# Four input projections of a decoder step with the weights held in TensorE and the tokens moving

**Profiler page.** One profiled execution on the slowest core, in us unless ns is written; L12 is line 12 of the kernel. 1 busy time (PEld: TensorE's weight loads), 2 busy tenths in 40 slices (PEclk: granted clock), 3 DMA queues, 4 the chain that ended last, 5 costly groups with the idle time before them and its releaser, 6 DMA issues.

```text
span 1188.1 us, 14251 instructions
## 1 busy us (share of the span) xinstructions
PE 1125.9 (95%) x5980; PEld 553.3 (47%) x5980; DVE 472.4 (40%) x976; ACT 186.9 (16%) x400; POOL 51.8 (4%) x65
## 2 busy tenths in 40 slices
PE   7999999999999998999998999999999999869984
PEld 5334343444444455777776673333333333333331
DVE  5000167499476552111124465233333333312342
ACT  2102332101222343000023331000000000000010
POOL 0000200100000023000000000000000000000001
PEclk9999999999999999999999999999999999979997
DMA  9833743655343277654456559999999999999996
GB/s 299 305 121 109 197 137 121 235 177 177 106 140 111 75 316 283 259 147 142 142 177 269 228 218 378 390 423 427 426 427 427 425 426 428 428 425 427 427 426 235
DMA packets 71757, 327.77 MB, mean 276 GB/s; under 512 B 14314, under 2 KB 18186, under 8 KB 55212
## 3 DMA queue, kind: packets, MB, share of 16 engines
q1 hardware_dynamic: 55536, 282.65, 60.9%
q0 software_dynamic: 8176, 37.22, 8.2%
q10 hardware_dynamic: 7980, 6.99, 2.4%
HBM read 318.45 MB, written 11.02 MB: 277 GB/s over the span
## 4 chain that ended last, share of the span: by engine, by line
PE 83%; DVE 8%; DMA 5%; ACT 2%; issue 1%; POOL 0%; SPq 0%; DVEq 0%; POOLq 0%; ACTq 0%
PE PS L760 21%; PE PS L1096 16%; PE PS L1375 13%; PE PS L1453 7%; PE PS L1334 5%; PE PS L733 3%; DMA ring<-in_w_up 3%; PE PS L1382 2%; DVE X L2174 2%; DVE top L2173 2%; PE PS L1438 1%; PE PS L1338 1%; PE PS L1446 1%; DMA ring<-in_cache_v,ids 1%; DMA out<-X 1%
## 5 line engine op out<-in xcount | busy, mean ns | idle before, releaser
L760 PE MATMUL PS<-ring,NC 128*128 128x512 f32 x704 | 320.8, 597 | 0.0
L760 PEld LDWEIGHTS PS<-ring,NC 128*128 128x128 f32 x704 | 127.4, 190 | 142.1 <-issue 139.7
L1096 PE MATMUL PS<-NC,ring 128*128 128x288 f32 x768 | 189.9, 407 | 1.6 <-DVE X L2331 0.5
L1375 PE MATMUL PS<-ring,NC 128*64 128x512 f32 x560 | 163.7, 605 | 7.4 <-DMA ring<-in_w_up 7.4
L1096 PEld LDWEIGHTS PS<-NC,ring 128*128 128x128 f32 x768 | 144.6, 190 | 42.3 <-issue 1.7
L2526 DVE TENSOR_TENSOR X<-X,PS 128x1024 f32<-128x1024 f32 x56 | 68.4, 1221 | 125.4 <-PE PS L1334 125.3
L1375 PEld LDWEIGHTS PS<-ring,NC 128*64 128x64 f32 x560 | 46.2, 138 | 101.2 <-issue 100.3
L1334 PE MATMUL PS<-XNN,NC 64*128 64x512 f32 x224 | 63.4, 643 | 2.8 <-DVE X L2526 1.3
L2014 ACT ACTIVATE NC<-PS,small 64x512 f32<-64x512 f32 x11 | 7.5, 680 | 289.1 <-PE PS L1375 255.0
L2331 DVE TENSOR_TENSOR X<-X,PS 128x288 f32<-128x288 f32 x16 | 7.3, 454 | 113.9 <-PE PS L1096 113.9
L2211 DVE SCALAR_TENSOR_TENSOR X<-XNN,wiP,X 128x128 f32<-128x128 f32 (+1 forms) x32 | 13.4, 418 | 82.8 <-ACT XNN L1740 82.0
(11 more groups left out here) (474 smaller groups left out, 1176.5 us busy)
## 6 DMA issues: line engine op xcount, KB each, us to landing
ring<-in_w_gate SPq DMA_DIRECT2D x27, 2048.0 KB, 19.4
ring<-in_w_up SPq DMA_DIRECT2D x21, 2048.0 KB, 15.4
ring<-in_w_in SPq DMA_DIRECT2D x36, 1024.0 KB, 5.0
ring<-in_w_down SPq DMA_DIRECT2D x14, 2048.0 KB, 18.1
ring<-in_w_out SPq DMA_DIRECT2D x16, 1024.0 KB, 5.1
nine<-in_w_down SPq DMA_DIRECT2D x6, 2048.0 KB, 21.6
NC<-in_w_up SPq DMA_DIRECT2D x5, 2048.0 KB, 18.4
XNN<-in_w_gate SPq DMA_DIRECT2D x5, 2048.0 KB, 19.4
```

The costliest lines, as they stand in the source:

```text
L760: last = mm(acc(n, t)[:, 0:width], lhs[:, kt, t * 128:(t + 1) * 128], slot(m)[:, k, 0:width], start=kt == 0, stop=kt == KT - 1)
L1096: last = mm(PS[:, j, 0:NT], slot(m)[:, k, 128 * j:128 * j + 128], src[:, kt, :], start=kt == 0, stop=kt == width * 4 - 1)
L1375: last = mm(PS[64 * half:64 * half + 64, 2, :], x[:, kt % 8, kt // 8, :], weights[half][:, kt % 8, :], start=kt == 0, stop=kt == KT - 1)
```

**Old kernel.**

| | before |
|---|---|
| time, median of 3 | 1191.45 us |
| span of the profiled execution | 1188.1 us |
| PE busy | 1125.9 us (95%) |
| PE weight load busy | 553.3 us (47%) |
| DVE busy | 472.4 us (40%) |
| ACT busy | 186.9 us (16%) |
| PE busy between 40 and 400 us | 359.3 us |
| PE busy between 400 and 440, 440 and 480 us | 36.89 us, 36.49 us |
| bytes moved, mean rate | 327.77 MB, 276 GB/s |
| share of the chain that ended last: PE, DVE, DMA | 83%, 8%, 5% |

**Task.**

```python
def project_mixer(n, w_in, ...):                 # n: normed tokens, 2048 wide
    p = n @ w_in                                 # 4688 columns, in chunks of 512
    a_u, a_v, b_q, b_k, b_v, i_q, i_k, i_w = split(p)
    u  = gelu(a_u)                               # chunks 0 and 1 (1024 columns)
    vn = rms_norm(gelu(a_v) by groups of 128)    # chunks 2 and 3
    qi = i_q                                     # chunks 7 and 8: 16 heads x 64
    ...
a_out = u * (einsum('gts,bnsgc->bntgc', tril(a_ws), vn) + a_b[g, t])   # 8 groups g, 128 positions t
b_out = sparse attention of q over the keys that an indexer (qi, wi, ki) picks
h = h + concat(a_out, b_out) @ w_out             # then cross-attention into memory, then 16 experts
```

**Patch.** Items 1, 2, 10 and 11 are computed the other way round: a 128x128 block of weights is stationary, and all 288 tokens move, so that one item is four tiles of 128 channels by 288 tokens, in four PSUM banks. ACT copies the tiles (through Gelu for u) to where the transposed form stood before. The folds, the transposes and the row transposes of these four items are gone. The spatial products are turned as well, so that they come out with channels on the partitions; the bias, which is then along the free dimension, is added by DVE from a table that is spread to all partitions by one DMA. The product u times mixed v is written straight to `mixT`. `first_keys` (transposes of the first three gathered key blocks) uses banks 3 and 5, `norm_item(11)` stands behind `lay_keys(3)` on DVE, and the counters of semaphores are renamed.

```diff
+        TURNED = [n for n in range(N_OUT) if ITEMS[n][:2] in {("in", 7), ("in", 8), ("in", 0), ("in", 1)}]
+        TILE_BANKS = {1: (3, 4, 5, 1), 2: (0, 2, 1, 5), 10: (0, 1, 2, 3), 11: (4, 0, 1, 2)}
...
-        INSIDE[3, 3] = [("row", 1)]
...
-        AFTER[N_OUT - 1] = [("probs", 15), ("first_keys", 0), ("item", N_OUT - 2), ("first_keys", 1), ("row", N_OUT - 2), ("value", 15), ("item", N_OUT - 1), ("row", N_OUT - 1)]
-        FOLDED = [n for n in range(NITEM) if ITEMS[n][0] == "in"]
+        AFTER[N_OUT - 1] = [("first_keys", 0), ("probs", 15), ("first_keys", 1), ("value", 15), ("first_keys", 2)]
+        FOLDED = [n for n in range(NITEM) if ITEMS[n][0] == "in" and n not in TURNED]
...
+            def turned_products(n):
+                if n >= 2:
+                    pe.wait_ge(S("acc_out"), n - 1)
+                for q in range(4):
+                    m = ring_n[0]
+                    pe.wait_ge(S(f"ring_in{m % NSLOT}"), 16 * (m // NSLOT))
+                    if n == 1:
+                        pe.wait_ge(S("n_laid"), 4 * q + 4)
+                    for j in range(4):
+                        if q == 0:
...
+                            if n == 11 and j:
+                                pe.wait_ge(S("tile_out"), tiles_out(10, j - 1))
+                        for k in range(4):
+                            kt = 4 * q + k
+                            last = mm(PS[:, TILE_BANKS[n][j], 0:NT], slot(m)[:, k, 128 * j:128 * j + 128], nT[:, kt, :],
+                                      start=kt == 0, stop=kt == KT - 1)
...
+                        for what, i in INSIDE.get((n, 4 * q + j), []):
+                            inside[what](i)
...
             def first_keys(b):
                 pe.wait_ge(S("acc_out"), N_OUT - 1)
+                pe.wait_ge(S("own_added"), 16)
...
-                            last = tr(PS[:, g % 2, i * 128:i * 128 + 128], keys_raw(b)[:, 4 * half + i, c, :], ident)
+                            last = tr(PS[:, 3 + 2 * (g % 2), i * 128:i * 128 + 128], keys_raw(b)[:, 4 * half + i, c, :], ident)
...
-                        last = mm(bank[:, i * 256:i * 256 + 256], wsT[:, g, :], vn[:, :, g * 128:g * 128 + 128],
-                                  start=True, stop=True)
+                        for t in range(2):
+                            last = mm(bank[:, i * 256 + t * 128:i * 256 + t * 128 + 128], vn[:, t, g * 128:g * 128 + 128], wsT[:, g, :],
+                                      start=True, stop=True)
...
+            def evacuate_tile(n, j):
...
+                if c >= 7:
+                    A(qiT[:, 4 * (c - 7) + j, :], PS[:, bank, 0:T], ACT.Copy)
+                    last = A(natS[:, b * 128 + R * j:b * 128 + R * j + R], PS[:, bank, T:NT], ACT.Copy)
+                else:
+                    last = A(mixT[:, 4 * c + j, :], PS[:, bank, 0:NT], ACT.Gelu)
+                last.then_inc(S("tile_out" if j < 3 else "acc_out"), 1)
...
-                    own(TT(nat[:, b, :, :], nat[:, b, :, :], vn[:, :, c * 512:c * 512 + 512], ALU.mult))
-                    TT(row, row, vnS[:, c, :], ALU.mult).then_inc(S("normed"), 1)
+                    dve.wait_ge(S("wsn_in"), 32)
+                    x = vn[:, :, c * 512:c * 512 + 512].rearrange("p t (g k) -> p t g k", g=4)
+                    rows = row_of(c).rearrange("p (g b q) -> p g b q", g=4, b=8)
+                    own(TT(x, x, bc(ABT[:, 4 * c:4 * c + 4, :], 1, [128, 2, 4, 128]), ALU.add))
+                    own(TT(rows, rows, bc(ABT[:, 4 * c:4 * c + 4, 0:NS], 2, [128, 4, 8, NS]), ALU.add))
+                    out = mixT[:, 4 * c:4 * c + 4, 0:T].rearrange("p g (t k) -> p t g k", t=2)
+                    TT(out, out, x, ALU.mult)
+                    out = mixT[:, 4 * c:4 * c + 4, T:NT]
+                    TT(out, out, row_of(c).rearrange("p (g r) -> p g r", g=4), ALU.mult).then_inc(S("normed"), 1)
...
-            item_normed(dve, N_OUT - 1)
-            V.memset(routeW, 0.0).then_inc(S("routew_zero"), 1)
...
             lay_keys(3)
+            norm_item(N_OUT - 1)
+            item_normed(dve, N_OUT - 1)
+            V.memset(routeW, 0.0).then_inc(S("routew_zero"), 1)
             sample_max(0)
```

More of the change, by code:

```diff
@@ L250, in decode_step, with tiles_out @@
         N_OUT, N_MQ = ITEM_OF["out", 0], ITEM_OF["mq", 0]
+        TURNED = [n for n in range(N_OUT) if ITEMS[n][:2] in {("in", 7), ("in", 8), ("in", 0), ("in", 1)}]
+        TILE_BANKS = {1: (3, 4, 5, 1), 2: (0, 2, 1, 5), 10: (0, 1, 2, 3), 11: (4, 0, 1, 2)}
+        TILES_BEFORE = {1: 0, 2: 4, 10: 8, 11: 11, N_OUT: 14}
+        TILES, ADDED = 3 * len(TURNED), TILES_BEFORE[N_OUT]
+        def tiles_out(n, j):
+            return TILES_BEFORE[n] + j + 1
         GROUPS = {("in", 7): 2, ("in", 8): 2, ("in", 6): 1, ("in", 4): 2, ("in", 5): 2,
                   ("in", 0): 2, ("in", 1): 2, ("mk", 0): 2}
-        AFTER = {n: ([("item", n - 1)] if ITEMS[n - 1][:2] in GROUPS else []) for n in range(1, N_OUT)}
+        AFTER = {n: ([("item", n - 1)] if ITEMS[n - 1][:2] in GROUPS and n - 1 not in TURNED else []) for n in range(1, N_OUT)}
         AFTER[0] = []
         AFTER[5] += [("weigh", 3)]
-        AFTER[N_OUT - 1] += [("item", N_OUT - 1)]
         INSIDE = {(4, 4 + u): [("pair", u)] for u in range(8)}
@@ L268, in decode_step @@
             INSIDE[3, 12 + i] = [("bias_tables", i)]
-        INSIDE[4, 3] = [("row", 2)]
         INSIDE[5, 3] = [("item", 3)]
@@ L306, in groups_through @@
                 steps += [what for kt in range(KT) for what in INSIDE.get((n, kt), [])]
-                for what in AFTER[n]:
-                    steps += [("fold", N_OUT - 1), what] if what == ("item", N_OUT - 1) else [what]
+                steps += AFTER[n]
                 for what in steps:
@@ L559, in _ @@
                             sp.dma_start(memX[:, t, :], mem_prompt[0, t * 128:(t + 1) * 128, :]).then_inc(S(f"mem_in{t}"), 16)
-            sp.wait_ge(S("stored_in6"), 16 * 5)
+            for stored, count in (("stored_in6", 5), ("stored_in2", 4), ("stored_in3", 4)):
+                sp.wait_ge(S(stored), 16 * count)
             for e in range(NEXP):
@@ L631, in _ @@
                 if j == 3:
+                    item_normed(pool, ITEM_OF["in", 2])
+                    pool.dma_start(NAT[:, 0:1024], bass.AP(a_b.tensor, 0, [[0, 128], [1, 1024]])).then_inc(S("wsn_in"), 16)
                     pool.wait_ge(S("ring_free"), 4 * N_OUT)
@@ L640, in _ @@
                     gather(values(5), cv, 5, "v_in1")
-                if j == 7:
-                    pool.wait_ge(S("misc_free"), groups_through(("item", N_OUT - 1)))
+                if j == 8:
+                    item_normed(pool, N_OUT - 1)
                     gather(values(4), cv, 4, "v_in1")
@@ L764, in products @@
                                 inside[what](i)
-                    if q == 0 and 8 < n < N_OUT:
-                        pe.wait_ge(S("part"), FOLDED.index(n - 1) + 1)
+                    if q == 0 and n == 9:
+                        pe.wait_ge(S("part"), FOLDED.index(8) + 1)
+                    if q == 0 and n == 3:
+                        pe.wait_ge(S("acc_out"), 3)
                     if lhs is not memT and n:
@@ L774, in products @@
                         inside[what](i)
+            def turned_products(n):
[8 more added lines that the diff above has]
+                        if q == 0:
+                            if (n, j) == (2, 2):
+                                pe.wait_ge(S("acc_out"), 2)
+                            if (n, j) == (10, 2):
+                                pe.wait_ge(S("part"), FOLDED.index(9) + 1)
+                            if (n, j) == (10, 3):
+                                pe.wait_ge(S("acc_out"), 10)
+                            if n == 11 and j:
[4 more added lines that the diff above has]
+                                      start=kt == 0, stop=kt == KT - 1)
+                        if q == 3 and j < 3:
+                            last.then_inc(S("tile_done"), 1)
+                        if j == 3:
+                            last.then_inc(S("ring_free"), 1)
+                            ring_n[0] += 1
+                            if q == (n == 1) and n - 1 in FOLDED:
+                                fold(n - 1)
+                        for what, i in INSIDE.get((n, 4 * q + j), []):
+                            inside[what](i)
             def fold(n):
@@ L840, in index_pair @@
                 if i == 0:
-                    pe.wait_ge(S("misc_free"), misc[0] - 1)
+                    pe.wait_ge(S("acc_out"), 3)
                 t, pair = i // 4, i % 4
@@ L854, in index_new @@
             def index_new(_):
+                pe.wait_ge(S("tile_out"), tiles_out(2, 3))
                 bank = group()
@@ L997, in _ @@
                         pe.wait_ge(S(f"k_in{b}"), 16)
[L998 to L1003, removed]
+                if n in TURNED:
+                    turned_products(n)
+                else:
+                    products(n)
+                for what, i in AFTER[n]:
```

(78 more changed lines are left out.)

33 lines of the change are left out of this document (14 added, 19 removed).

**Forecast.** TensorE was taken to set the pace where the change acts. A gross gain of 14.6 us, less 1, 2 and 1 us, was put at 11 to 13, taken as 12.5 us: 1179 us, range 1173 to 1185.

**Effect.** Change in run time: -0.73%.

The changed kernel took 1182.47 us (median of 4 runs, 1181.74 to 1183.73), the kernel before beside it 1190.67 us (median of 4, 1188.49 to 1192.59). The ratio is 0.9927, with a 95% interval of 0.9906 to 0.9949: faster by 8.2 us.

A forecast was written before the change was run, and what follows sets the result against it.

The forecast's parts named there:

- That TensorE bounds the input projections, and that its time there is the kernel's time: From 40 to 400 us TensorE is busy 359.3 of 360 us, so the four items' TensorE cost is the kernel's cost.
- The product term: Per turned item: 29.2 us of products and 4.3 us of strips removed, 31.6 us of turned matmuls added.
- Folds, transposes and rows: Removed per turned item: a fold of 0.4 us, and eight transposes with a row, about 1.4 us.
- The spatial products: Going from 8 of 256 columns, 4.0 us, to 16 of 128 costs perhaps 1 us more.
- Short waits at the tile copies and for the first laid tokens: At the seam of items 10 and 11 and in item 1, waits may take another microsecond.
- The tail: Behind item 11, about 3 us of transposes go; 2 us are given back to key copies and DVE bias additions.
- The saved time should shift the rest unchanged: Output projection and experts, with their weight loads, start when TensorE gets there, so they only move earlier.
- The sum: Whole kernel: 14.6 - 1 - 2 - 1, given as some 11 to 13 us gained, 12.5 us taken.
- The rival: Behind item 11, DVE's new order delays the gathers by more than the gain; kernel ends at 1196 us; slower 0.02.

**Why the prediction was right in direction and too high in size.**

The prediction was 1179 us, 1173 to 1185, from a gain of 12.5 us, with 0.93 for faster. The kernel came out faster, at 1182.47 us, inside the range; the gain was 8.2 us.

**The main cause.** The gain is TensorE work in the input projections. Turning an item means that its weights are stationary and the 288 tokens move. Turning the two index items (1 and 2) alone gave 4.4 us (ratio 0.9964, 0.9950 to 0.9978) and turning the two u items (10 and 11) alone gave 3.5 us (0.9969, 0.9954 to 0.9985). In the trace the four items and what hangs on them are 9.3 us shorter up to the first product of the attention scores: 6.9 us up to the end of item 11 and 2.4 us behind it, which were lost again before the output projection. Of the 6.9 us half are the products, which save only 0.7 to 1.1 us per item, 3.5 us in all. Fold, transposes and row transposes are about 1.3 us for each of the two index items, one more fold 0.3 us and the spatial products 0.5 us.

**That TensorE bounds the input projections, and that its time there is the kernel's time: right.** With the index items alone turned, 4.7 us saved before item 10 became 4.9 us at the output projection and 4.4 us at the end.

**The product term was mis-sized: the step that failed.** I had priced a product of 512 columns at 0.911 us, a strip for the 32 sample tokens at 0.267 and a turned product at 0.495 us, each as busy time over count, and got 33.5 against 31.6 us per item, 1.9 us less (unrounded it is 1.8 us, and the gross gain 14.4 us). Measured from start to start they are 0.884, 0.25 and 0.486 us; an index item's products went from 32.2 to about 31.1 us, 1.1 us less (65.22 to 62.77 us for two, of which one fold is 0.33 us), and with the attention steps between them those of a u item went down by some 0.7 us (79.09 to 76.90 us for two, less a fold of 0.33 us and 0.5 us of the spatial products). The reason is in the columns. With 256 instead of 288 tokens moving, a turned product took 0.432 instead of 0.486 us, so a moving column costs 1.69 ns in both. Four strips run side by side, so the old item streams 32 x 512 + 4 x 512 = 18,432 columns and the turned one 64 x 288 = 18,432, which is 31.1 us for either. The strips were no waste to be removed; what goes is their seams, 0.27 us per quarter item: with the strips of the index items left out of the old form, a quarter took 1.13 us less, of which four strips' columns are 0.86 us. The prediction said that the two forms cost about the same per column, and yet took the strips as a net gain. The Trainium skill has both halves of this. "FP8 and Floating Point Precision", section "TensorE Precision Notes", says that true FP32 takes 4 passes; four passes at 2.4 GHz are an estimate of 4/2.4 = 1.67 ns per column, and the trace's 1.69 ns agrees. "TensorEngine Tiling (Array Packing)", section "Key Properties", says that changing the tiling mode drains the array, and the 0.27 us at the strips agrees with that in kind.

Why the busy sums overstate: at each change of line the recorded lengths of two neighbours overlap. Eight products on end are recorded as 7.13 us, and the strips start 7.07 us after them; two products between small steps are recorded as 1.88 us, and the next step starts after 1.71 us. The kernel before had eight such changes per index item at its strips alone; the index items of the changed one have hardly any. "Trainium Kernel Development and Optimization" of the Trainium skill, section "Performance Expectations", warns that "matmul busy time (the `TensorMatrix` row) is a bad metric for how close a kernel is to roofline, because matmuls are pipelined"; in this trace busy time is a poor measure of the price too: 0.911 us by busy time, 0.884 us from start to start.

**Folds, transposes and rows: too high by 0.5 us per item.** I had 1.8 us per item; the index items show about 1.3 us.

**The spatial products: wrong in sign.** I had 1 us more. From the first of them to the next product of item 11 they took 4.72 us before (404.22 to 408.94) and 4.21 us after (398.55 to 402.76): 16 of 128 columns cost no more than 8 of 256.

**Short waits at the tile copies and for the first laid tokens: they did not come.** I had 1 us; the turned matmuls, in all 256 of them, waited 0.1 us.

**The tail: right that part would be lost, but more was lost than I gave back.** I had 3 us of transposes behind item 11, of which 2 us would be lost. The stretch from item 11 to the first score product went from 15.05 to 12.62 us, 2.4 us less, with waits of 1.07 us for a DVE key copy (0.35 us before) and of 1.34 us for a key copy behind ScalarE's table load (0.43 us before). From item 11 to the output projection, though, it was 49.0 us before and 50.4 and 49.0 us in two profiles of the changed kernel, so nothing was left of it. With DVE making its key copies ahead of the bias work, and the table load moved ahead too, the first stretch was 10.8 us, a wait of 2.4 us for DVE came a little later, and the kernel was no faster (1185.36 us beside 1182.11 us).

**"The saved time should shift the rest unchanged": not quite.** Of 9.3 us, 5.8 us were left at the start of the output projection in the first profile of the changed kernel, and 6.8 us in the second. The stretch up to the last gathered values was 0.7 to 1.1 us longer, with a wait for them of 2.8 to 3.2 us instead of 2.1, and the stretch from there to the projection took 7.8 to 8.8 us instead of 6.1, at a granted clock that was partly 1.2 GHz. The prediction had no term for the clock. From the projection on, the profiled kernels took about the same, 715.8 us before and 714.8 and 716.3 us after; the profiled executions differ by 6.8 and 6.2 us in all, where the medians of the timed runs differ by 8.2 us. Over the timed runs side by side the mean granted clock was 0.981 before (median of 13) and 0.980 in the changed kernel (median of 6), too little to say whether the fall near 456 us comes on top of those that both kernels have later or in place of one.

**The sum.** My terms, 14.6 - 1 - 2 - 1, make 10.6 us, and I wrote "some 11 to 13" and took 12.5 without a reason. With the product term at its measured size (3.5 instead of 7.6 us for the four items) the same sum would have been 6.5 us; the interval of the measured ratio is a gain of 6.1 to 11.2 us. That it comes so near is in part luck: the 1 us of waits and the 1 us for the spatial products, which did not come, stand against a tail of which nothing was left and a clock that fell.

**The rival**, a tail in which the new order on DVE delays the gathers and the kernel ends at 1196 us, did not come. Part of it did: TensorE waited 1.3 us for DVE between 400 and 475 us instead of 0.7, and 3.2 us for the gathers instead of 2.1. That DVE's order delayed the gathers is not shown.

**What to carry to other kernels.**

Price a matmul from start to start within a run of its own kind, not as busy time over count, above all where short groups alternate. Before turning operands, count the streamed columns of both forms, with strips that run side by side counted once: where the counts are equal, only the seams and the work around the products (folds, transposes, copies) can be gained. Where work leaves the stretch in which another engine's table load or copy was hidden, look at what that engine has ahead of the next thing that TensorE needs.

**What the runs showed of the hardware.**

A lowered granted clock came in the attention over the gathered keys, between 440 and 470 us, in all five profiles with turned u items and in none of the three others, in or just behind TensorE's wait for the last gathered values. The length of that wait does not explain it: it was 1.85 to 3.2 us with the fall and 1.8 to 2.1 us without. In the kernel with the reordered DVE work a second fall came at a wait of 2.4 us for DVE. The Trainium skill, "TensorE: Matmul & The Clock Gate", section "Part 1: The HAM clock gate (the "warmup" mystery)", says that the throttled state is the default and that activity releases it; that the fall stands at a wait agrees. What in the turned u items makes TensorE lose its clock there was not settled. The stretch from that wait to the output projection took 7.6 to 8.8 us in the five profiles and 6.13 us in each of the three others, so the fall costs at most 1.4 to 2.6 us there.

Runs of one kernel spread with the clock only in part: in the twelve of the kernel with the u items alone turned, the slowest (1190.68 us) had a mean clock of 0.975 and the fastest (1184.25 us) 0.982, but the second slowest (1189.58 us) had 0.981.
